# Where a second mixing head splits the memory input, and the order of two steps on TensorE

**Profile.** The page is one execution under the profiler, slowest core; times in us unless marked ns, Lnnn a source line. Parts: engine busy times, 40 slices in busy tenths (PEclk is TensorE's granted clock), DMA queues, the critical chain, the costliest instruction groups (busy, mean ns, idle before and its releaser), DMA issues.

```text
span 1806.2 us, 29904 instructions
## 1 busy us (share of the span) xinstructions
PE 1778.2 (98%) x10326; PEld 1557.8 (86%) x10326; DVE 1258.7 (70%) x1560; ACT 944.1 (52%) x1253; POOL 641.4 (36%) x631
## 2 busy tenths in 40 slices
PE   9999999999999999999999999999999999999997
PEld 7888888888878888888888888888888888888886
DVE  6676676666577887777777644444887688888754
ACT  5454444445366555555555533334655577665532
POOL 4714444434734333211111322222253155561032
PEclk9989999999999999999999999999999999999999
DMA  8434444445555555555555455556555444444453
GB/s 312 159 133 164 163 163 165 163 163 210 186 207 190 186 186 187 191 194 192 188 186 186 169 189 190 192 190 202 177 186 197 163 165 169 173 168 147 181 186 116
DMA packets 50429, 326.57 MB, mean 181 GB/s; under 512 B 5712, under 2 KB 6352, under 8 KB 17744
## 3 DMA queue, kind: packets, MB, share of 16 engines
q1 hardware_dynamic: 49808, 323.86, 50.5%
q10 hardware_dynamic: 576, 2.11, 0.3%
HBM read 323.85 MB, written 2.10 MB: 180 GB/s over the span
## 4 chain that ended last, share of the span: by engine, by line
PE 86%; DVE 5%; issue 4%; ACT 2%; DMA 1%; POOL 1%; SPq 0%; ACTq 0%; DVEq 0%; POOLq 0%
PE ps L1757 54%; PE ps L1758 27%; PE ps_lev L1832 2%; DVE wlo L942 1%; DMA stage<-in_w_a 1%; ACT whi L440 1%; POOL mixed L1677 1%; PE ps_sc L1796 1%; PE ps_t L1786 1%; PE ps_t L2080 0%; DVE x_in L1236 0%; DVE fs L1488 0%; PE bank_a L1801 0%; DVE tmp L948 0%; DVE y L1233 0%
## 5 line engine op out<-in xcount | busy, mean ns | idle before, releaser
L1757 PE MATMUL ps<-act_a,whi 128*128 128x512 f32 x3072 | 1079.3, 395 | 2.8 <-DVE wlo L942 1.4
L942 DVE TENSOR_TENSOR wlo<-stage,whi 128x2048 fp32r<-128x2048 f32 (+1 forms) x316 | 707.9, 2241 | 250.6 <-ACT whi L440 246.5
L1758 PE MATMUL ps<-act_a,wlo 128*128 128x256 f32 x3072 | 859.7, 280 | 0.0
L1757 PEld LDWEIGHTS ps<-act_a,whi 128*128 128x128 f32 x3072 | 578.0, 188 | 130.0 <-DVE wlo L942 2.0
L440 ACT ACTIVATE whi<-stage 128x2048 fp32r<-128x2048 f32 (+1 forms) x316 | 569.4, 1802 | 124.9 <-DMA stage<-in_w_down 104.3
L1758 PEld LDWEIGHTS ps<-act_a,wlo 128*128 128x128 f32 x3072 | 578.1, 188 | 0.3
L1757 PE MATMUL ps<-big,whi 128*128 128x512 f32 x1584 | 551.8, 393 | 4.0 <-DVE big L1342 2.6
L1758 PE MATMUL ps<-big,wlo 128*128 128x256 f32 x1584 | 442.7, 280 | 0.0
L1757 PEld LDWEIGHTS ps<-big,whi 128*128 128x128 f32 x1584 | 297.3, 188 | 71.3 <-issue 2.9
L447 ACT ACTIVATE small<-ps 128x256 f32<-128x256 f32 x247 | 94.1, 381 | 475.1 <-PE ps L1758 475.0
L1758 PEld LDWEIGHTS ps<-big,wlo 128*128 128x128 f32 x1584 | 297.4, 188 | 0.1
(11 more groups left out here) (354 smaller groups left out, 1329.7 us busy)
## 6 DMA issues: line engine op xcount, KB each, us to landing
stage<-in_w_a SPq DMA_DIRECT2D x166, 1024.0 KB, 4.8
stage<-in_w_b SPq DMA_DIRECT2D x87, 1024.0 KB, 4.8
stage<-in_w_down SPq DMA_DIRECT2D x64, 704.0 KB, 4.1
stage<-in_w_a SPq DMA_DIRECT2D x8, 256.0 KB, 9.7
mem_raw<-in_memT SPq DMA_DIRECT2D x1, 2048.0 KB, 9.3
mem_again<-in_memT SPq DMA_DIRECT2D x1, 2048.0 KB, 9.2
x_in<-in_xT ACTq DMA_DIRECT2D x3, 512.0 KB, 8.9
x_in<-in_xT SPq DMA_DIRECT2D x3, 512.0 KB, 7.4
```

The lines of the kernel that those rows point to most:

```text
L942: dve.tensor_tensor(wlo[:, slot, part], stage[:, slot, part], whi[:, slot, part].bitcast(F32), ALU.subtract).then_inc(w_lo, 1)
L1757: pe.matmul(dst, whi[:, slot, c * P:(c + 1) * P], act, start=start, stop=False)
L1758: return pe.matmul(dst[:, T:2 * T], wlo[:, slot, c * P:(c + 1) * P], act[:, 0:T], start=False, stop=stop)
```

**Old kernel.**

| | before |
|---|---|
| time, median of 3 runs | 1806.44 us (1804.89 to 1806.96) |
| the profiled execution's own time | 1807.98 us |
| its span in the trace | 1806.2 us |
| mean granted TensorE clock | 0.996 |
| PE busy | 1778.2 us, 98% |
| DVE busy | 1258.7 us, 70% |
| ACT busy | 944.1 us, 52% |
| POOL busy | 641.4 us, 36% |

**Task.**

```python
u = rms_norm(h, ln_mix_pre[l])
hq, hf, hi, hg, aq, ak, av = jnp.split(u @ w_in[l], split_at, axis=-1)
o_rec = hgrn2_mixer(hq, hf, hi, hg, lb_all[l], hgrn_norm[l])
o_att = dilated_attention_mixer(aq, ak, av)
mixed = jnp.concatenate([o_rec, o_att], axis=-1) @ w_out[l]
...
mkv = rmsnorm(mem, mem_norm_g[l]) @ w_mem_kv[l]
mk, mv = jnp.split(mkv, 2, axis=-1)
```

**Modification.** ScalarE's high parts of the memory input were made in two halves, eight tiles behind the inverse root of the first head's recurrence and eight at the end of the second head. They are now made in three pieces: eight tiles ahead of the evacuation of the second head's second block, four ahead of the third's and four ahead of the fourth's. The waits for the constants and for the memory input move to the front with them. VectorE's low parts, eight and eight tiles before, are now four behind the first head's levels 0 to 3, three behind its levels 4 to 7, and nine where the first half stood (behind `recurrence_variance(0)`). On TensorE `early_levels(0)` is put ahead of `attention_turned(0)`.

```diff
@@ -487,8 +487,8 @@
             norm(rstd[:, :], "x", ps_a)
 
 
-            def mem_hi(half):
-                for k in range(half * KT // 2, (half + 1) * KT // 2):
+            def mem_hi(tiles):
+                for k in tiles:
                     split_hi(xs_mem[:, k, 0:T], mem_raw[:, k, :], "xs_mem_hi", column("mem_norm_g_2", k))
 
             def attention_turned(n):
@@ -546,20 +546,22 @@
                 hi(start, 1, 8, 3)
                 tanh(ef, hfx, "hf_lin", "hf_tanh", 1, scale=0.5)
                 attention_turned(0)
+                act.wait_ge(s("consts_in"), 7 * 16)
+                act.wait_ge(s("mem_in"), 16)
+                mem_hi(range(8))
                 evac(u + 1, 0)
                 hi(start, 1, 8, 4)
                 tanh(eq, hqx, "hq_lin", "hq_tanh", 1)
                 attention_out(0)
                 cross(0)
+                mem_hi(range(8, 12))
                 evac(u + 2, 1)
                 hi(start, 1, 8, 5)
                 recurrence_squared(0)
+                mem_hi(range(12, KT))
                 evac(u + 3, 0)
                 hi(start, 1, 8, 6)
                 inverse_root(var[:, :], (s("var_ready"), 1), s("o_norm"))
-                act.wait_ge(s("consts_in"), 7 * 16)
-                act.wait_ge(s("mem_in"), 16)
-                mem_hi(0)
                 evac(u + 4, 1)
                 hi(start, 1, 8, 7)
                 turned(vtok, "i_turned", "vtok_ready", 1)
@@ -573,7 +575,6 @@
                 tanh(eg, hgx, "hg_lin", "hg_tanh", 1)
                 turned(avtok, "av_turned", "avtok_ready", 1)
                 recurrence_squared(1)
-                mem_hi(1)
 
             def mixers_head(i, before, memory=True):
 
@@ -1003,8 +1004,8 @@
             dve.wait_ge(*event("x_norm"))
 
 
-            def mem_lo(half):
-                for k in range(half * KT // 2, (half + 1) * KT // 2):
+            def mem_lo(tiles):
+                for k in tiles:
                     dve.wait_ge(*step("xs_mem_hi", k + 1))
                     dve.scalar_tensor_tensor(out=xs_mem[:, k, T:2 * T], in0=mem_raw[:, k, :],
                                              scalar=column("mem_norm_g_2", k), in1=xs_mem[:, k, 0:T].bitcast(F32),
@@ -1127,12 +1128,14 @@
                 scaled(u, 1, hfx[:, :], "hf_lin")
                 lo(start, 1, 8, 3)
                 place_levels(0, range(4))
+                mem_lo(range(4))
                 add(u + 1, 0)
                 scaled(u + 1, 0, hqx[:, :], "hq_lin", factor=0.5)
                 lo(start, 1, 8, 4)
                 decay_made(1, levels=1)
                 query_made(1)
                 place_levels(0, range(4, LEVELS))
+                mem_lo(range(4, 7))
                 add(u + 2, 1)
                 lo(start, 1, 8, 5)
                 scaled(u + 2, 1, iT[:, :], "i_ready")
@@ -1142,7 +1145,7 @@
                 lo(start, 1, 8, 6)
                 scaled(u + 3, 0, aqT[:, :], "aq_ready", factor=SCALE)
                 recurrence_variance(0)
-                mem_lo(0)
+                mem_lo(range(7, KT))
                 add(u + 4, 1)
                 lo(start, 1, 8, 7)
                 scaled(u + 4, 1, akT[:, :], "ak_ready")
@@ -1159,7 +1162,6 @@
                 lo(start, 1, 8, 9)
                 attention_weights(1)
                 gate_made(1)
-                mem_lo(1)
 
             def mixers_head(i, before, memory=True):
                 start, u = G_MIX - 2, U_MIX + i * 8 - 2
@@ -1904,8 +1906,8 @@
             def second_head():
                 start, u = G_MIX - 1, U_MIX + 7
                 whole(start, 1, 8, 0, u, 1, act_a)
+                early_levels(0)
                 attention_turned(0)
-                early_levels(0)
                 whole(start, 1, 8, 1, u + 1, 0, act_a)
                 attention_out(0)
                 levels(0, range(4, LEVELS + 1))
```

**After the run.** The kernel needs nearly the same time, 0.34% less.

| | before | after |
|---|---|---|
| time, median | 1806.44 us (1804.89 to 1808.31, 7 runs) | 1800.38 us (1800.00 to 1800.75, 7 runs) |
| ratio, 95% interval | | 0.9966 (0.9956 to 0.9975) |
| the profiled execution's own time | 1807.98 us | 1800.38 us |
| its span in the trace | 1806.2 us | 1798.6 us |
| mean granted TensorE clock | 0.996 | 0.998 |

The kernel became 6.1 us faster. The two profiled executions differ by 7.6 us; the one of before was 1.5 us above its median. The spread shrank with the time.

A forecast was written before the change was run, and what follows sets the result against it. TensorE was taken to bound this stretch, with two gaps that matter. The sum was 1806.4 - 1.1 - 1.9 - 4.4 + 0.9 = 1799.9, say 1800.0 us, range 1797.8 to 1804.2.

The forecast's parts named there:

- The gap ahead of the scores: TensorE ahead of the second head's scores, which need akT: the 3.9 us gap shrinks to about 2, saving 1.9 us.
- The swap of two steps on TensorE: First head: level products run ahead of the transposes while VectorE finishes the weights, so the 1.1 us gap goes.
- The clock: Behind the scores' gap: a gap of about 2 us leaves the clock full, saving about 4.4 us of slower work.
- New short waits: Second head's levels 4 to 7 come earlier than VectorE has placed levels 0 to 3: 0.9 us lost.
- The way to a slower kernel: First blocks: early splits delay evacuations, opening a gap of 4 us or more with clock drop; about 1811 us; slower 0.03.

**Why the prediction came true, and which of its terms were off.**

**The main cause.** Of the 6.1 us gained (1806.44 to 1800.38), more than half is TensorE's clock. The kernel before left TensorE idle for 3.9 us ahead of the second head's scores; the granted clock then fell from full (2.4 GHz) to half (1.2 GHz), and in the profiled execution it stayed there from about 97 to 107 us, though TensorE worked without a pause from 98.06 us on. With that gap filled by matmuls on zeros and nothing else changed, the kernel of before went from 1807.21 to 1803.72 us: 3.5 us is what the clock cost by itself, with an interval of 1.6 to 4.9. The change shortened the gap to 1.9 us, since VectorE no longer idles for the high parts ahead of akT, the operand that the scores need, and the clock stayed full. In the changed kernel with three more low parts put ahead of akT the gap was 3.6 us, the clock fell again in the profiled execution, and the median time was 1805.83 us.

The Trainium skill's page "TensorE: Matmul & The Clock Gate", in the section on why this matters for your kernels, advises against long idle gaps between bursts of matmuls, since the clock goes back to half behind them. The traces agree: behind 3.9 us of idle time the clock read 0.50 (0.53 with only the order of the two steps on TensorE changed), behind 3.6 us 0.50, and behind 1.9 and 1.3 us it read 1.00 in each profiled execution.

**The gap ahead of the scores (predicted 1.9 us shorter, measured 2.0).** The prediction followed VectorE's list up to akT: 2.6 us of idle time for the first high part goes, and a ninth low part of 0.56 us is added. Both came true. VectorE's idle time is gone and its nine tiles take 5.09 us. With the high parts alone moved, and eight tiles in the list, the gap was 1.3 us and the time 1799.78 us. So the high parts' early place is what works; taking nine low parts there instead of eight gives 0.6 us back.

**The swap of two steps on TensorE (predicted 1.1 us, measured about 1).** The gap of 1.1 us ahead of the transposes is filled by the level products. The kernel before with this swap alone took 1806.31 us beside 1807.30, with an interval that includes no change, so the gain is not shown by the times alone; the traces show 1.4 us at that place.

**The clock (predicted 4.4 us, measured 3.5 in the median).** The mechanism was right: the half clock came from the idle gap, and behind a gap of about 2 us the clock stayed up. The second half of that was a guess, and the prediction said so: it had seen only gaps of 1.1 us leave the clock alone. With the swap left out, two runs of seven seem to have lost the clock even so, so the guess came out with little to spare. The size came from a single profiled execution, which at 1807.98 us was one of the slower ones of its kernel; there filling the gap saves 4.2 us between the scores and the third head (15.24 to 11.03). One execution with the swap alone had half clock for about 3.4 us and took 1803.41 us. The term should have been scaled to the median.

**New short waits (predicted 0.9 us of loss, measured 0.2).** The prediction charged this for the second head's levels 4 to 7, which TensorE at full clock reaches sooner. They waited hardly at all: from the scores to the third head the changed kernel needs 11.24 us, and the kernel before with its gap filled, where VectorE starts to place the levels 0.2 us sooner behind the scores, 11.03. This is the step that missed most in proportion. It was too large by 0.7 us and the clock's term by 0.9, with opposite signs. So it is partly luck that the sum of 1800.0 us lies only 0.4 from the measured 1800.38.

**The way to a slower kernel.** It was that the early splits would hold up evacuations. ScalarE, which now makes the high parts of the memory input in three early pieces, has 0.9, 3.7 and 2.2 us of idle time left behind them, and TensorE shows no new wait there, so it never came near.

**What stays open.** With the splits moved and the swap left out, two of seven runs took 2.7 and 2.5 us more than the median at a lower mean clock (1804.60 and 1804.35 us at 0.996). The profiled one of the seven, not one of these two, had the same gap of 1.9 us. The changed kernel showed none such in seven runs, nor did the one with the high parts alone moved in five. Whether the earlier gap of 1.2 us, which is all that the swap takes away, makes the fall likelier or whether seven runs were too few to see it, was not tried.

**What to carry to other kernels.**

Where the engine that bounds the kernel is TensorE, price an idle gap by its own length and by what the clock does behind it: the 3.9 us gap here cost another 3.5 us. Look for it where the granted clock dips in a trace, and first find the instruction that the other engine idles for ahead of the late operand; moving that producer into an existing idle place was enough, and moving the consumers too gave some of it back. When a size is read off one profiled execution, compare that execution's own time with the median first.

**What the runs showed of the hardware.**

- The half-clock stretch has no fixed length. Behind the same 3.9 us gap it lasted about 10 us in the profiled execution of the kernel before, 9 of them with TensorE busy without a pause, and about 3.4 us, all of them busy, with the swap alone. This can account for much of the kernel's spread (3.2 us over 25 runs and 5.3 us over another 15 before, 0.75 us over 7 after the change), but not for all of it: one of the 25 took 1806.56 us at a mean clock of 0.998. The same page of the Trainium skill says, in its part on the HAM clock gate, that the gate's timing runs free of the kernel, so that the moment of a transition varies between runs, by half a microsecond either way. That the moment varies agrees with these traces; by how much does not, as the two stretches here differ in length by about 7 us.
- Whether a gap brings the clock down seems not certain either: of the changed kernel with three more low parts ahead of akT, a gap of 3.6 us when profiled, one of ten runs shows neither the time nor the mean clock of a fall (1801.77 us, 0.998). That run was not profiled.
- One and the same GpSimd instruction took 2.87 us in the profiled execution of the kernel before and 0.74 us in that of the changed kernel with three more low parts ahead of akT, where TensorE's wait of 1.0 us for it was gone. What decides between the two durations was not tried. GpSimd's timelines, of the first and of the second:

```profile
548.76 2.87 POOL L1614 TENSOR_TENSOR acc<-mixed 128x256 f32<-128x256 f32 x1
```

```profile
546.71 0.74 POOL L1615 TENSOR_TENSOR acc<-mixed 128x256 f32<-128x256 f32 x1
```

- In the kernel before, a low part of 128x256 took 0.56 us on VectorE in the first eight tiles, beside a busy GpSimd, and 0.41 us in the last eight (3.26 us in all), beside an idle one. That GpSimd is the cause was not tried:

```profile
119.61 3.26 DVE L1009 SCALAR_TENSOR_TENSOR big<-mem_raw,vec,big 128x256 fp32r<-128x256 f32 x8
```
